# The skip term of an SSD scan folded into its decay matrix, and one inverse taken as two chains

**Trace summary.** One profiled execution on the slowest core, in us unless ns is written; L12 is line 12 of the kernel. 1 busy time (PEld: TensorE's weight loads), 2 busy tenths in 40 slices (PEclk: granted clock), 3 DMA queues, 4 the chain that ended last, 5 costly groups with the idle time before them and its releaser, 6 DMA issues.

```text
span 2569.9 us, 30397 instructions
## 1 busy us (share of the span) xinstructions
PE 2406.2 (94%) x12022; PEld 1942.5 (76%) x12022; DVE 1364.3 (53%) x2161; ACT 1020.2 (40%) x1687; POOL 153.9 (6%) x116
## 2 busy tenths in 40 slices
PE   3899899978899998999999899999999899999997
PEld 2788787734699876888887668888888667888885
DVE  8566774488566534444445654434344554444445
ACT  3544457623432554233255354222235354322222
POOL 0000000000000010000031301000002301000002
PEclk9999999965799999999999999999999999999998
DMA  5233425511343422222232202222223201222222
GB/s 237 99 123 123 164 83 164 190 32 38 89 115 92 152 82 84 99 98 99 91 106 74 66 1 78 97 97 98 99 88 108 66 25 42 98 99 96 93 98 82
DMA packets 124477, 248.29 MB, mean 97 GB/s; under 512 B 58096, under 2 KB 58864, under 8 KB 123568
## 3 DMA queue, kind: packets, MB, share of 16 engines
q1 hardware_dynamic: 106320, 234.02, 27.7%
q10 hardware_dynamic: 18016, 12.33, 1.6%
HBM read 221.13 MB, written 25.17 MB: 96 GB/s over the span
## 4 chain that ended last, share of the span: by engine, by line
PE 81%; DVE 8%; ACT 4%; DMA 3%; issue 2%; ACTq 0%; SPq 0%; POOL 0%; DVEq 0%
PE bank L1219 18%; PE bank L1221 18%; PE bank L1220 18%; PE bank L1082 4%; PE bank L928 4%; PE bank L1379 3%; PE bank L1370 2%; DMA raw<-in_s_qkvx 2%; DVE cacc L2020 2%; PE bank L927 1%; PE bank L392 1%; PE bank L1405 1%; PE bank L394 1%; PE bank L393 1%; DMA modw<-in_w_mod 1%
## 5 line engine op out<-in xcount | busy, mean ns | idle before, releaser
L1666 ACT ACTIVATE whi<-raw 128x1024 fp32r<-128x1024 f32 (+1 forms) x267 | 277.7, 1041 | 927.8 <-PE bank L1221 923.2
L1219 PE MATMUL bank<-ahi,whi 128*128 128x512 f32 x1152 | 454.9, 395 | 9.1 <-DVE alo L2421 6.0
L1220 PE MATMUL bank<-alo,whi 128*128 128x512 f32 x1152 | 451.2, 392 | 0.0
L1221 PE MATMUL bank<-ahi,wlo 128*128 128x512 f32 x1152 | 450.9, 391 | 0.0
L2303 DVE TENSOR_TENSOR wlo<-raw,whi 128x1024 fp32r<-128x1024 f32 (+1 forms) x267 | 326.3, 1222 | 135.4 <-ACT whi L1666 134.9
L1219 PE MATMUL bank<-bhi,whi 128*128 128x512 f32 x736 | 286.8, 390 | 0.0
L1221 PE MATMUL bank<-bhi,wlo 128*128 128x512 f32 x736 | 286.6, 389 | 0.0
L1220 PE MATMUL bank<-blo,whi 128*128 128x512 f32 x736 | 286.6, 389 | 0.0
L1219 PEld LDWEIGHTS bank<-ahi,whi 128*128 128x128 f32 x1152 | 218.0, 189 | 59.2 <-issue 10.6
L1221 PEld LDWEIGHTS bank<-ahi,wlo 128*128 128x128 f32 x1152 | 217.9, 189 | 45.7
L1220 PEld LDWEIGHTS bank<-alo,whi 128*128 128x128 f32 x1152 | 217.8, 189 | 45.8 <-issue 1.4
(11 more groups left out here) (421 smaller groups left out, 3974.9 us busy)
## 6 DMA issues: line engine op xcount, KB each, us to landing
raw<-in_s_gu SPq DMA_DIRECT2D x88, 512.0 KB, 3.2
raw<-in_s_qkvx SPq DMA_DIRECT2D x34, 512.0 KB, 4.8
late_modw<-in_w_mod SPq DMA_DIRECT2D x32, 512.0 KB, 3.8
raw<-in_s_up SPq DMA_DIRECT2D x32, 512.0 KB, 3.2
raw<-in_s_down SPq DMA_DIRECT2D x32, 512.0 KB, 3.2
raw<-in_s_dn SPq DMA_DIRECT2D x32, 512.0 KB, 3.2
raw<-in_s_win SPq DMA_DIRECT2D x24, 512.0 KB, 3.2
raw<-in_s_zg SPq DMA_DIRECT2D x16, 512.0 KB, 4.0
```

What stands on the lines that cost most here:

```text
L1219: pe.matmul(out, w_hi, x_hi, start=start, stop=False)
L1220: pe.matmul(out, w_hi, x_lo, start=False, stop=False)
L1221: return pe.matmul(out, w_lo, x_hi, start=False, stop=stop)
L1666: act.activation(whi[u % 2][:, 0:width[u + 2] * P], raw[u % 2][:, 0:width[u + 2] * P], ACT.Identity).then_inc(hi_ready, 1)
```

**Starting point.**

| | before |
|---|---|
| time, median of 3 | 2571.68 us |
| profiled execution | 2571.75 us |
| its span | 2569.9 us |
| PE busy | 2406.2 us (94%) |
| DVE busy | 1364.3 us (53%) |
| ACT busy | 1020.2 us (40%) |
| mean granted TensorE clock | 0.955 |
| stage of the change | 546 to 665.3 us of the span |

**Task.**

```python
def ssd_scan(xh, dt, A, Bm, Cm, h0, return_y):       # chunks of 128 tokens, 16 heads of 64
    ...
    lmat = jnp.exp(jnp.where(causal[:, :, None], seg, -jnp.inf))
    scores = jnp.einsum('bcihn,bcjhn->bcijh', C_c, B_c) * lmat
    y = (jnp.einsum('bcijh,bcjhp->bcihp', scores, xdt)
         + jnp.einsum('bcihn,bchpn->bcihp', C_c, h_prev) * jnp.exp(acum)[..., None])
    ...
# the mixer adds ssd_D[h] * x[h] to the sum of both directions' y

def gdn_scan(q, k, v, g, beta, S0, return_y):         # chunks of 64, 8 heads
    ...
    tmat = (jnp.eye(Q) + jnp.where(strict, kk, 0.0))
    sol = lax.linalg.triangular_solve(tmat, rhs, left_side=True, lower=True, unit_diagonal=True)
    ...
```

**Patch.** The skip term goes into the decay matrix: where `wmat` of a head was decay times scores, ssd_D times the identity is now added to it by VectorE, one `scalar_tensor_tensor` for each head, and the scaled copy `xd`, its semaphore and TensorE's products of `xd` with the identity are gone. The order of TensorE's products within a pair is now by head. The third inverse block is no longer transposed to make one chain of 128 partitions: it is two chains of 64 partitions (2 upper, 3 lower), each with its memset, its eliminations and its closing copy, and its store is of the same form as the other two.

```diff
-            def store_mixed():
-
-                sp_.wait_ge(inv_done[2], 64)
-                sp_.dma_start(xb_dram[2][0:64], XB[2][0:64, :]).then_inc(xb_stored, 16)
-                sp_.dma_start(xv_dram[2][64:P], XB[2][64:P, :]).then_inc(xv_stored, 16)
-                sp_.wait_ge(inv_done[2], 65)
-                sp_.dma_start(xb_dram[2][64:P], XT[2][64:P, :]).then_inc(xb_stored, 16)
-                sp_.dma_start(xv_dram[2][0:64], XT[2][0:64, :]).then_inc(xv_stored, 16)
...
-            store_mixed()
+            store_inverse(2, (2, 3))
@@ TensorE, head pair b of round ci
-                    heads = [(2 * b + e, bank[6 + gr][64 * e:64 * e + 64, (b % 4) * P:(b % 4 + 1) * P]) for e in range(2)]
-                    if b % 4 == 0:
-                        pe.wait_ge(xd_ready, 2 * ci + gr + 1)
-                    for h, dst in heads:
-                        pe.matmul(dst, xd[:, h * 64:(h + 1) * 64], const("ident"), start=True, stop=False)
                     need(w_ready)
-                    for h, dst in heads:
-                        wm = pe.matmul(dst, xtm[:, c * D + h * 64:c * D + (h + 1) * 64], wmat[:, h % 8 * P:(h % 8 + 1) * P], start=False, stop=False)
-                    wm.then_inc(w_used, 1)
-                    for d in range(2):
-                        slot = ci if d == 0 else 3 - ci
-                        for h, dst in heads:
+                    for hh_ in range(2):
+                        h = 2 * b + hh_
+                        dst = bank[6 + gr][64 * hh_:64 * hh_ + 64, (b % 4) * P:(b % 4 + 1) * P]
+                        wm = pe.matmul(dst, xtm[:, c * D + h * 64:c * D + (h + 1) * 64], wmat[:, h % 8 * P:(h % 8 + 1) * P], start=True, stop=False)
+                        if hh_:
+                            wm.then_inc(w_used, 1)
+                        for d in range(2):
+                            slot = ci if d == 0 else 3 - ci
                             o = (d * 4 + slot) * 512 + (h % 8) * 64
@@ VectorE, the inverses
-            chains = ((0, slice(0, P), True), (1, slice(0, P), False), (2, slice(0, P), True))
+            chains = ((0, slice(0, P), True), (1, slice(0, P), False), (2, slice(0, 64), True), (2, slice(64, P), False))
...
-                pair, m = (0, 1) if n < 16 else (2,), n % 16
+                pair, m = (0, 1) if n < 16 else (2, 3), n % 16
...
-                    if n == 16:
-                        r = slice(64, P)
-                        after(dve.tensor_copy(three(XT[2], r), UB[2][r, :].rearrange("p (i c) -> p c i", i=32)))
-                        after(dve.tensor_copy(UB[2][r, :], XT[2][r, :]))
@@ VectorE, the skip term
-            def scaled_x(ci, gr):
-
-                c = NCTX + ci
-                if ci:
-                    dve.wait_ge(y_full, 2 * ci - 1 + gr)
-                else:
-                    dve.wait_ge(st_full, 10)
-                dve.tensor_tensor(xd[:, gr * 512:(gr + 1) * 512].rearrange("p (h e) -> p h e", h=8),
-                                  xtm[:, c * D + gr * 512:c * D + (gr + 1) * 512].rearrange("p (h e) -> p h e", h=8),
-                                  scal4(vc("ssdD", 8 * gr, 8), 64), ALU.mult).then_inc(xd_ready, 1)
-
             for ci in range(4):
                 c = NCTX + ci
-                scaled_x(ci, 0)
...
                     after(dve.tensor_tensor(w2, pair[:, :, 0], pair[:, :, 1], ALU.add))
-                    dve.tensor_tensor(w2, w2, b4(stb[:, gr * P:(gr + 1) * P], 2), ALU.mult).then_inc(w_ready, 1)
-                    if hp == 2:
-                        scaled_x(ci, 1)
+                    after(dve.tensor_tensor(w2, w2, b4(stb[:, gr * P:(gr + 1) * P], 2), ALU.mult))
+                    for e in range(2):
+                        h = 2 * hp + e
+                        w = wmat[:, h % 8 * P:(h % 8 + 1) * P]
+                        ins = dve.scalar_tensor_tensor(out=w, in0=const("ident"), scalar=vc("ssdD", h, 1), in1=w, op0=ALU.mult, op1=ALU.add)
+                    ins.then_inc(w_ready, 1)
                     inverse_steps(8 * ci + hp)
```

More of the change, by code:

```diff
@@ L425, in build_kernel @@
         xwb = [at(f"xwb{s}", 52 + 4 * s, (P, D)) for s in range(2)]
-        xd = at("xd", 56, (P, D))
         halfsel = at("halfsel", 52, (P, 8 * P), F32R)
@@ L458, in build_kernel @@
          r_ready, dr_full, nv_ready, o_full, o_added, s_full, s_ready, xv_stored) = (sem(n) for n in scan_names)
-        inv_done = [sem(f"inv_done{x}") for x in range(3)]
-        xd_ready = sem("xd_ready")
+        inv_done = [sem(f"inv_done{x}") for x in range(4)]
         pre_loaded = [sem(f"pre_loaded{q}") for q in range(4)]
@@ L804, in _ @@
                     if t == 4:
-                        sp_.wait_ge(xb_stored, 64)
-                        sp_.wait_ge(xv_stored, 64)
+                        sp_.wait_ge(xb_stored, 48)
+                        sp_.wait_ge(xv_stored, 48)
                     n = 4 * (t - 1) + q + 1
@@ L1682, in _ @@
                 load_corners(0, q)
-            act.wait_ge(xb_stored, 64)
-            act.wait_ge(xv_stored, 64)
+            act.wait_ge(xb_stored, 48)
+            act.wait_ge(xv_stored, 48)
             for q in range(4):
```

**Predicted.** VectorE was taken to pace rounds 1 and 2, TensorE 3 and 4, which become VectorE rounds; by round +3.4, +2.7, +3.6 and +5.3 us, together +15 us, gave 2586.5 us, range 2578 to 2593 us.

**Outcome.** Slower: a run takes 1.8% more time than it did.

| | before | after |
|---|---|---|
| time, median | 2570.19 us (4 runs, 2568.36 to 2571.75) | 2616.03 us (4 runs, 2612.99 to 2618.6) |
| ratio to before, 95% interval | | 1.0176 (1.0164 to 1.0188) |
| span of the profiled execution | 2569.9 us | 2613.7 us |
| mean granted TensorE clock | 0.955 | 0.946 |
| output stage of the SSD | 117.9 us | 163.4 us |

The kernel is 1.76% slower, by 45.8 us, where +15 us was forecast. The stage accounts for it: counted from VectorE's first `cpm` product of a round to that of the next one (and for the last to the memset of `DB` behind the barrier), it grew by 45.6 us. After it, both kernels need about the same, 1904.6 and 1903.3 us.

What follows compares the result with a forecast made beforehand.

Steps and rivals of the forecast that it cites:

- the direction: Whole kernel: the change makes it slower, +15 us to 2586.5 us; chance of slower 0.90.
- What bounds the stage: SSD output stage: VectorE paces rounds 1 and 2 (busy 26.5 of 28.5 us), TensorE the last two.
- TensorE's saving: Output stage: identity products go, 0.63 us per head pair, some 20 us, but the saving vanishes because TensorE then waits.
- The two chains: Rounds 3 and 4: splitting the last block makes them VectorE rounds, about 6.5 us more busy time each, mostly absorbed by slack.
- The premise that time goes with elements per partition: VectorE's third block: splitting it into two chains of 64 partitions halves nothing.
- The skip term on VectorE: Output stage: two scalar_tensor_tensor at 0.20 us and 0.1 us of waiting, 0.5 us a pair, +16 us over 32 pairs.
- The way to the other side: Output stage: new operations hide behind eliminations, 16 x 0.63 us come off, about 6 us is added, 2567 us; faster 0.05.
- The range: Whole kernel: the time after the change lies within 2578 to 2593 us, around 2586.5 us.

**Why the prediction was wrong: the direction held, the size was a third.**

The forecast was slower by 15 us, to 2586.5 us within 2578 to 2593; the kernel became slower by 45.8 us, to 2616.0 us. The main cause of the measured outcome is that two changes of order took away an overlap inside two engines: TensorE's products for the two heads no longer run side by side, and VectorE's eliminations on alternate halves of the partitions no longer overlap. The stage of four rounds grew from 117.9 to 163.4 us. With the heads' products alternating again in the changed kernel it took 151.6 us, with the third block as one chain again 156.2 us, and with both put back, so that only the skip term stayed in the matrix, 129.5 us. So 33.9 of the 45.6 us hang on the two together and 11.7 us on the skip term. A form that leaves out both losses, with the heads alternating and both chains starting at partition 0, took 138.3 us (one execution, and its third inverse block is not the right one). By this, and taken in this order, the lost overlaps make up 25.1 us, 11.8 for TensorE's and 13.3 for VectorE's, and the second chain's own work 8.8 us. The effects don't add up singly, because each engine hides the other's loss: the order by head costs 26.7 us while VectorE is light (129.5 to 156.2), and 11.8 us when the two chains already hold it (151.6 to 163.4).

**What bounds the stage.** It was said that VectorE paces the first two rounds and TensorE the last two. For the kernel before that was right but for the second round: there the chain of waits runs through VectorE only up to 594.2 us of the span and then, for the last 13.5 of 29.4 us, through TensorE. In the changed kernel it is the other way round: TensorE paces rounds 1 and 2 (busy 37.5 of 38.9 us in the second) and VectorE most of 3 and 4.

**TensorE's saving.** It was said that the identity products, 0.63 us a pair, go and that TensorE then only waits. This is the first step that failed. Each head's products were moved together, and that was given no cost. A product of one head has 64 columns of weights, and its result goes to partitions 0 to 63 or 64 to 127 of the bank. In the kernel before, the heads alternate and their products run two at a time: both heads' state products took 1.05 us. By head, one head's take 1.04 us and the other's as much again. A pair grew from 3.06 to 4.28 us, though its identity products were gone, and so TensorE came to pace rounds 1 and 2. That it is the half and not the shared place in PSUM was shown by alternating products that both write the same half, in different banks (one execution): 2.94 us for the six products of a pair instead of 1.68. By head they took 3.32 us. The other 0.38 us are likely, though not shown, two more changes between the two shapes of weights: products with `wmat` took 0.43 us behind the identity products of the same shape, and 0.63 us where they come first. By this the saving itself was 0.43 us a pair (2.11 to 1.68 us of these products), not 0.63.

The Trainium skill says in "TensorE: Matmul & The Clock Gate", Part 3, Packing small matmuls, that small matmuls at different tile positions run at once in the same array, and that the column of the position follows from the partition at which the output starts in PSUM. The traces agree: 0.62 us for one head's product with `wmat`, 0.63 us for both heads' when they alternate.

**The two chains.** It was said that rounds 3 and 4 become VectorE rounds like 1 and 2, which means 0.33 us an elimination instruction, at 33.4 and 33.1 us. This is the second step that failed: the overlap that this 0.33 us holds was taken over to a form that hasn't got it. The premise that time goes with elements per partition was right: 64x252 took 416 ns, and 128x252 took 416 to 422. But successive instructions on the lower and the upper half didn't overlap and cost 0.45 us each, where two on the same partitions cost 0.33. Put into the kernel before by themselves, the two chains made rounds 3 and 4 8.5 and 7.7 us longer; together with the skip term they came to 42.3 and 40.1 us. When both chains started at partition 0, with 128 partitions each in round 3 and with 64 in round 4, the same rounds took 35.8 and 33.3 us. So it is not the number of partitions that matters, but the change of the starting partition. That it isn't a shared tile either shows in the changed kernel itself: behind an elimination on the upper half, even a product on other tiles started 0.03 us after its end, where it started 0.08 us before it when both covered all partitions.

The Trainium skill states this in "VectorE: DVE Perf Modes", Two Vector instructions with no wait between them: an instruction whose start quadrant (of 32 partitions) differs from the last one's "starts only when every earlier Vector instruction has finished". The trace agrees: 0.45 us from start to start at a duration of 0.42.

**The skip term on VectorE.** It was said that the two additions of the skip term and the wait ahead of them cost 0.5 us a pair. The mechanism was right and the size was not: the additions took 349 ns each and 0.53 us for both from start to start, and the product ahead of them 0.11 us more than before, so 0.64 us. Over 32 pairs that is 4.5 us more than the 16 of the forecast, less where TensorE leads. Alone, with the scaled copies of x gone, the skip term in the matrix cost 11.7 us of the stage and 16.4 us of the time (2586.6 us).

**The way to the other side.** The strongest case for a faster kernel, 2567 us, was that the new operations hide behind the eliminations and TensorE's saving counts. Nothing of it was seen: in the changed kernel with the heads' products alternating again, VectorE was busy for 30.6 of 33.8 us of the second round, and the round was 4.3 us longer than in the kernel before.

**The range.** It ended at 2593 us and was drawn around one sum of durations. The two losses, some 12 and 13 us in the stage, were outside of it, because every instruction was priced at its interval in the old order. The form without them was 20.5 us longer in the stage than the kernel before and 26.1 us slower in its one execution, 2596.1 us: 3 us above the end of the range, which was thus narrow even without the losses.

**What stays open.** Stage and time do not agree to the microsecond. With the heads alternating in the changed kernel, the stage is 11.8 us shorter and the time only 6.2. With the third block as one chain, the stage is 7.3 us shorter and the median 15.1, but the profiled executions, whose stages were read, differ by 8.2. With the skip term alone, the stage is 11.7 us longer than before and the time 16.4; its stage began 2.1 us later and what follows took 2.0 us more. Why is not shown. The start of the stage moved by up to 5.9 us between profiles, and one kernel's executions ran from 2599.4 to 2607.3 us with the mean clock between 0.954 and 0.948.

**What to carry to other kernels.**

Price an instruction by its distance to the next one in the order in which it will stand, not by its duration or its distance in the old order. Small products that share the array belong side by side in the program, alternating between the halves of the output partitions, as grouping them by head doubled their time here (3.32 us a pair for 1.68). Keep successive VectorE instructions on the same starting partition; the transpose that makes one chain of 128 partitions out of two halves costs two copies, 1.06 and 0.69 us here, and without it the stage was 16.2 us longer.

**What the runs showed of the hardware that was not expected.**

- Two fp32 products of 128 columns whose results go to different halves of the partitions took 0.63 us together, and one alone 0.62; on the same half, in different banks, two took 1.04 us. TensorE's granted clock was 0.50 in these stretches.
- An elimination instruction of 64 partitions by 231 elements cost 0.42 us from start to start when the next one began at the other half, and 0.31 us when it began at the same partition.
- `scalar_tensor_tensor` on 128x128 f32 in SBUF took 349 ns, where `tensor_tensor` on 128x135, with seven elements more, took 290 to 296.
